# Expert 0's rows through its selection matrix and a turn, late routing work, and another seating of the experts

## What was changed

Expert 0's rows are first multiplied in the other order (selection matrix stationary, 512 columns of rows moving), copied to `gate`, then turned into `xg` with transposes. The part of the routing on VectorE that the spans need is a function of its own, `route_late`, called behind expert 0's gate clip; the first span's matrices are built behind `wpick`, and the span is gathered behind expert 0's down product instead of behind its up product. Seats 5 and 6 get small experts, and the eight largest sit on 7, 10, ..., 28.

```diff
--- before.py
+++ after.py
@@ -1591,14 +1591,14 @@
                                          "row_s", "left_s", "spot_s", "gath_t", "gath_s", "rows_d"))
             sq_s, sum_t, mean_s, log_s, rs_s = norm
             seat_s, SEAT0 = exp_s, 1
-            GROUPS, OWN_GROUPS = 2 * NSPAN, 2
+            GROUPS, OWN_GROUPS = 2 * NSPAN, 4
             IN_BRANCH = 'taken only where the loop count is below NSPAN'
             SEAT_BANK, BEGIN_BANK = 6, 4
             BUILD0 = 9 * 16 + NC
             built_s = hm_s
 
             def group_banks(x, i):
-                k = (0, 6 if isinstance(i, int) else 2)[x]
+                k = 2 * x
                 return ps[:, k:k + 2, :].rearrange("p a (c n) -> p (a c) n", n=SPAN)
 
             def route_pool(pool):
@@ -1639,9 +1639,12 @@
                     act.wait_ge(hr_t, tau + 1)
                     nc.scalar.activation(r(h2h[0:n, tau, :]).rearrange("p (a b) -> p a b", a=2),
                                          ps[0:n, 2 * tau:2 * tau + 2, :], ACT.Copy).then_inc(hr_s, 1)
+                for a in range(2):
+                    act.wait_ge(gath_t, a + 1)
+                    nc.scalar.activation(gate[:, a, :], ps[:, a, :], ACT.Copy).then_inc(gath_s, 1)
                 for x in range(2):
-                    act.wait_ge(gath_t, x + 1)
-                    nc.scalar.activation(xg[:, 4 * x:4 * x + 4, :], ps[:, x, :].rearrange("p (c n) -> p c n", n=CAP),
+                    act.wait_ge(gath_t, 2 + x + 1)
+                    nc.scalar.activation(xg[:, 4 * x:4 * x + 4, :], ps[:, 2 + x, :].rearrange("p (c n) -> p c n", n=CAP),
                                          ACT.Copy).then_inc(gath_s, 1)
 
             def keep_span(act, i):
@@ -1683,15 +1686,27 @@
                     last = nc.tensor.matmul(ps[:, SEAT_BANK, 3 * E:4 * E], ones[0:n, :], sel[0:n, tau, :], start=tau == 0, stop=tau == 2)
                 last.then_inc(rank_t, 1)
                 pe.wait_ge(hr_s, NTILE)
+                pe.wait_ge(spot_s, 1)
+
+                def own_rows(rows, tau, a, first, last):
+                    return nc.tensor.matmul(ps[:, a, :], r(S_own[tau]), r(rows[:, tau, HALF * a:HALF * a + HALF]), start=first, stop=last)
+
+                pe.wait_ge(left_s, 1)
+                for rows, tau in ((h2h, 0), (h2h, 1), (h2l, 0)):
+                    for a in range(2):
+                        own_rows(rows, tau, a, (tau, rows is h2h) == (0, True), False)
                 pe.wait_ge(left_s, NTILE)
-                pe.wait_ge(spot_s, 1)
+                for a in range(2):
+                    own_rows(h2l, 1, a, False, False)
+                    own_rows(h2h, 2, a, False, True).then_inc(gath_t, 1)
+                flat_rows = gate[:].rearrange("p a n -> p (a n)")
                 for x in range(2):
+                    pe.wait_ge(gath_s, x + 1)
                     for c in range(4 * x, 4 * x + 4):
-                        last = gather_chunk(ps[:, x, CAP * (c % 4):CAP * (c % 4) + CAP], c, S_own)
+                        last = nc.tensor.transpose(ps[:, 2 + x, CAP * (c % 4):CAP * (c % 4) + CAP], adjacent(flat_rows, c), ident[:])
                     last.then_inc(gath_t, 1)
-                    if x == 0:
-                        pe.wait_ge(seat_s, SEAT0 + 2)
-                        nc.tensor.matmul(ps[:, SEAT_BANK, 0:3 * E], ones[0:E, :], table, start=True, stop=True).then_inc(rank_t, 1)
+                pe.wait_ge(seat_s, SEAT0 + 2)
+                nc.tensor.matmul(ps[:, SEAT_BANK, 0:3 * E], ones[0:E, :], table, start=True, stop=True).then_inc(rank_t, 1)
                 pe.wait_ge(seat_s, SEAT0 + 3)
                 nc.tensor.matmul(ps[:, BEGIN_BANK, 0:E], ones[0:E, :], later, start=True, stop=True).then_inc(rank_t, 1)
 
@@ -1703,24 +1718,24 @@
 
             def gather_span(pe, i):
 
-                if isinstance(i, int):
-                    pe.wait_ge(gate_s, i + 1)
-                else:
-                    pe.wait_ge(hT_s, 3 * i + 3)
+                pe.wait_ge(hT_s, 3 * i + 3)
                 pe.wait_ge(spot_s, i + 2)
                 for x in range(2):
                     for c in range(4 * x, 4 * x + 4):
                         last = gather_chunk(group_banks(x, i)[:, c % 4, :], c, S_span)
                     last.then_inc(gath_t, 1)
-                if not isinstance(i, int):
-                    pe.wait_ge(gath_s, 2 * i + OWN_GROUPS + 1)
+                pe.wait_ge(gath_s, 2 * i + OWN_GROUPS + 1)
+
+            def choose(this):
+                return nc.vector.tensor_scalar(chosen[0:3 * E, :], ones[0:3 * E, 0:MID], expert_row[0:3 * E, bass.ds(this, 1)], None,
+                                               ALU.mult).then_inc(chosen_s, 1)
+
+            def over_e(a):
+                return a.unsqueeze(2).to_broadcast([P, NTILE, E])
 
             def route_vector(dve):
                 def link(ins):
                     order.link(dve, ins)
-
-                def over_e(a):
-                    return a.unsqueeze(2).to_broadcast([P, NTILE, E])
 
                 link(nc.vector.tensor_scalar(gw[:], SC2, 1.0, None, ALU.add))
                 link(nc.vector.tensor_tensor(gw[:], gw[:], n2w.unsqueeze(2).to_broadcast([P, NC, NSEQ]), ALU.mult))
@@ -1776,6 +1791,8 @@
                 ins.then_inc(spot_s, 1)
                 left(1)
                 left(2)
+                dve.wait_ge(row_s, P // E + 1)
+                choose(0)
                 dve.wait_ge(rank_t, 2)
                 nc.vector.tensor_reduce(cmax[:], ps[:, SEAT_BANK, 3 * E:4 * E], AX.X, ALU.max)
                 nc.vector.memset(narrow[:, E:E + 1], 0.0)
@@ -1818,6 +1835,11 @@
                     nc.vector.memset(first[:, b, E:E + 1], NPOS)
                     ins = nc.vector.tensor_scalar(first[:, b, 0:E], seat_begin[:], float(CAP * b), float(NPOS), ALU.add, ALU.min)
                 ins.then_inc(seat_s, 1)
+            def route_late(dve):
+                def link(ins):
+                    order.link(dve, ins)
+
+                ranks = ps[:, 7, 0:NTILE * E].rearrange("p (a e) -> p a e", a=NTILE)
                 dve.wait_ge(exp_s, 1)
                 link(nc.vector.tensor_tensor(wt[:], wt[:], sel[:], ALU.mult))
                 link(nc.vector.tensor_reduce(need[:], wt[:], AX.X, ALU.add))
@@ -1835,7 +1857,6 @@
                 for kb in range(NSPAN):
                     ins = nc.vector.tensor_scalar(spots[:, kb], p8[:, :, 0:TOPK], float(-1 - SPAN * kb), None, ALU.add)
                 link(ins)
-                build_first_span(dve)
                 dve.wait_ge(seat_s, SEAT0 + 4)
 
             def build_first_span(dve):
@@ -2021,9 +2042,6 @@
                     act.wait_ge(piece_t, PIECES * i + 4)
                     act.wait_ge(gate_s, i + 1)
                     nc.scalar.activation(sig[:], gate[:], ACT.Sigmoid, scale=ALPHA).then_inc(sig_s, 1)
-                    if first_of_pass and b == 0:
-                        keep_span(act, 0)
-
                     for k in range(2):
                         act.wait_ge(turn_t, 3 * i + k + 1)
                         act.wait_ge(hid_s, 3 * i + k + 1)
@@ -2032,6 +2050,8 @@
                     act.wait_ge(turn_t, 3 * i + 3)
                     act.wait_ge(hid_s, 3 * i + 3)
                     nc.scalar.activation(hT[:, 1], ps[:, 3, :].rearrange("p (j s) -> p j s", j=4), ACT.Copy).then_inc(hT_s, 1)
+                    if b == 0 and first_of_pass:
+                        keep_span(act, 0)
                     if b == 0 and not first_of_pass:
                         with act.If(e < NSPAN):
                             keep_span(act, nc.s_assert_within(e, 1, NSPAN - 1, skip_runtime_bounds_check_because=IN_BRANCH))
@@ -2219,8 +2239,6 @@
                         from_tokens(1, 2, blocks)
 
                     by_width(mine, b, up)
-                    if first_of_pass and b == 0:
-                        gather_span(pe, 0)
                     if not first_of_pass:
                         by_width(before, b, lambda blocks: last_pairs(i - 1, blocks, True))
 
@@ -2236,11 +2254,11 @@
                             product(i, 2, 4, blocks, lambda blk, c: hT[:, blk, c % 4, MID * (c // 4):MID * (c // 4) + MID], ready)
                         if not first_of_pass:
                             pe.wait_ge(comb_s, 4 * i)
-                        elif b == 0:
-                            pe.wait_ge(gath_s, OWN_GROUPS + 2)
                         turn_put(i, blocks)
 
                     by_width(mine, b, down)
+                    if b == 0 and first_of_pass:
+                        gather_span(pe, 0)
                     if b == 0 and not first_of_pass:
                         with pe.If(e < NSPAN):
                             gather_span(pe, i)
@@ -2330,12 +2348,14 @@
                     this = expert_at(dve, e)
                     if not start:
                         dve.wait_ge(piece_t, PIECES * i)
-                    nc.vector.tensor_scalar(chosen[0:3 * E, :], ones[0:3 * E, 0:MID], expert_row[0:3 * E, bass.ds(this, 1)], None,
```

(10 more changed lines are left out.)

## What the kernel has to compute

```python
def moe_ffn(xf, w_router, b_router, w_gate, b_gate, w_up, b_up, w_down, b_down):
    logits = xf @ w_router + b_router
    top_val, top_idx = lax.top_k(logits, TOP_K)          # 4 of 32
    top_w = jax.nn.softmax(top_val, axis=-1)
    ...
    def expert_block(args):
        xb, e = args
        gate = jnp.minimum(xb @ w_gate[e] + b_gate[e], 7.0)
        up = jnp.clip(xb @ w_up[e] + b_up[e], -7.0, 7.0)
        glu = gate * jax.nn.sigmoid(1.702 * gate)
        return ((up + 1.0) * glu) @ w_down[e] + b_down[e]
    ...
    y = zeros.at[tok_sorted].add(rows * w_sorted)
```

## Baseline

| what | value |
|---|---|
| time, median of 3 | 1691.54 us (1690.79 to 1693.17) |
| profiled execution | 1693.79 us, span 1692.0 us |
| TensorE busy | 1524.2 us (90%) |
| VectorE, ScalarE, GpSimd busy | 44%, 22%, 11% |
| mean granted TensorE clock | 0.957 |
| L2118 matmuls, each of gate, up, down | 672, 32 for a block of up to 64 rows |
| L2095 matmuls, each of gate, up, down | 1216, 64 for an expert |
| HBM read | 487.45 MB; 422 GB/s in most slices of 42.3 us from 761 us on |
| weight piece, issue to landing | 15.0 us (gate), 15.6 (up), 14.8 (down) |

### Its profile

One profiled execution on the slowest core, in us unless ns is written; L12 is line 12 of the kernel. 1 busy time (PEld: TensorE's weight loads), 2 busy tenths in 40 slices (PEclk: granted clock), 3 DMA queues, 4 the chain that ended last, 5 costly groups with the idle time before them and its releaser, 6 DMA issues.

```text
span 1692.0 us, 27361 instructions
## 1 busy us (share of the span) xinstructions
PE 1524.2 (90%) x10131; PEld 878.8 (52%) x10132; DVE 750.6 (44%) x1515; ACT 377.6 (22%) x765; POOL 181.4 (11%) x288
## 2 busy tenths in 40 slices
PE   5999999998899999678899999999999899888996
PEld 3676786964566776445544444334343434334344
DVE  2466343346430011645624536345363554535446
ACT  2354122120412000222311212112121221212113
POOL 2011211301004100144800000000000000000000
PEclk8999999999799999789999999999999999999998
DMA  9419216231185342199998999999999999999994
GB/s 337 157 65 283 100 50 219 81 112 50 50 262 208 114 176 108 54 397 404 422 422 329 422 374 422 422 422 422 390 423 422 422 421 422 422 422 422 422 422 200
DMA packets 115090, 494.69 MB, mean 292 GB/s; under 512 B 9947, under 2 KB 27548, under 8 KB 65831
## 3 DMA queue, kind: packets, MB, share of 16 engines
q1 hardware_dynamic: 113426, 493.64, 73.7%
q10 hardware_dynamic: 1608, 0.28, 0.1%
HBM read 487.45 MB, written 6.43 MB: 292 GB/s over the span
## 4 chain that ended last, share of the span: by engine, by line
PE 39%; DMA 7%; DVE 6%; issue 3%; POOL 2%; ACT 2%; DVEq 1%; ACTq 0%; SPq 0%
PE ps_moe L2118 26%; PE ps_moe L2095 5%; DMA ext<-in_w_gate 5%; PE ps_moe L1701 2%; DMA ring<-in_w_down 2%; DVE hid L2349 2%; PE ps_moe L2178 2%; POOL xs L1863 1%; PE ps_moe L2138 1%; POOL matrix L1874 1%; DVE yrow_b L2317 1%; PE ps_moe L2064 1%; DVE hid L2352 1%; PE ps_moe L2134 1%; PE ps_moe L2169 1%
## 5 line engine op out<-in xcount | busy, mean ns | idle before, releaser
L776 PE MATMUL ps_mix<-hT,ring 128*128 128x320 f32 x896 | 263.3, 446 | 9.7 <-DVE ring L1330 5.6
L776 PEld LDWEIGHTS ps_mix<-hT,ring 128*128 128x128 f32 x896 | 170.3, 195 | 89.3 <-issue 20.3
L2118 PE MATMUL ps_moe<-ring,hT_moe 128*64 128x512 f32 x672 | 151.9, 610 | 3.1 <-ACT hT_moe L2034 3.1
L2118 PE MATMUL ps_moe<-ext,xg 128*64 128x512 f32 x672 | 148.5, 599 | 4.2 <-issue 3.1
L2118 PE MATMUL ps_moe<-ring,xg 128*64 128x512 f32 x672 | 147.1, 594 | 0.0
L2349 DVE TENSOR_SCALAR hid<-ps_moe 128x256 f32<-128x256 f32 (+1 forms) x96 | 48.7, 507 | 149.9 <-PE ps_moe L2064 110.9
L2118 PEld LDWEIGHTS ps_moe<-ring,hT_moe 128*64 128x64 f32 x672 | 54.3, 141 | 93.1 <-issue 92.7
L2118 PEld LDWEIGHTS ps_moe<-ext,xg 128*64 128x64 f32 x672 | 48.1, 138 | 94.8 <-issue 92.9
L2326 DVE TENSOR_TENSOR work<-work,ps_moe 128x640 f32<-128x640 f32 x124 | 96.0, 814 | 1.0
L2095 PE MATMUL ps_moe<-ring,hT_moe 128*32 128x256 f32 x1216 | 76.9, 398 | 21.6 <-DMA ring<-in_w_down 12.4
L2118 PEld LDWEIGHTS ps_moe<-ring,xg 128*64 128x64 f32 x672 | 47.0, 137 | 91.1 <-issue 91.1
(11 more groups left out here) (424 smaller groups left out, 2172.6 us busy)
## 6 DMA issues: line engine op xcount, KB each, us to landing
ext<-in_w_gate SPq DMA_DIRECT2D x128, 1024.0 KB, 15.0
ring<-in_w_up SPq DMA_DIRECT2D x128, 1024.0 KB, 15.6
ring<-in_w_down SPq DMA_DIRECT2D x128, 1024.0 KB, 14.8
ring<-in_w_in SPq DMA_DIRECT2D x18, 2048.0 KB, 7.9
ring<-in_w_ada SPq DMA_DIRECT2D x12, 2048.0 KB, 8.5
ext<-in_state_gdn_rec SPq DMA_DIRECT2D x8, 512.0 KB, 7.4
out_rec_sample<-ext SPq DMA_DIRECT2D x8, 512.0 KB, 6.0
ring<-in_w_branch_b SPq DMA_DIRECT2D x2, 2048.0 KB, 8.2
```

The costliest lines, as they stand in the source:

```text
L776: last = nc.tensor.matmul(out, ring[:, place(i), k, P * j:P * j + P], rhs[:, k, :], start=k == 0, stop=k == NC - 1)
L2118: ends = [nc.tensor.matmul(ps[MID * a:MID * a + MID, bank + blk, :], lhs(blk, c), w[:, k, HALF * a:HALF * a + HALF], start=c == 0 and not ...
```

## Timing with the edit

The edit cost 0.51% of the run time.

The changed kernel takes 1699.53 us (median of 6, 1697.70 to 1707.66) beside 1691.88 us for the kernel before on the same chip (median of 6, 1685.25 to 1694.61). The ratio is 1.0051, 95% interval 1.0027 to 1.0074: slower by half a per cent.

What follows compares the result with a forecast made beforehand. TensorE and the weight DMA, one expert's buffer between them, were taken to limit in turn. Seat 7 at 900 + 484.5 for five cycles + 284.5 for ten last seats + 5 waiting + 23.5 tail = 1697.5, taken as 1697 us; range 1687 to 1705.

Steps and rivals of the forecast that it cites:

- the limits alternate: From expert 0 on, TensorE (51.0 us per large expert) and the weight DMA (29.8 us per expert) limit in turn.
- a full buffer stops the DMA: Above about 30 us of lead over TensorE the DMA stops: about 29 us of stalls in all, 17 before.
- A cycle of large, small and middle at 96.9 us: From seat 7, five cycles of three experts take 96.9 us each against 89.5 of DMA, so lead grows.
- Expert 1 starting 3.5 us earlier: At the start, the DMA starts 5.7 us earlier, but expert 1, behind span 0's gather, only about 3.5 us.
- some of the start would end in a full buffer: Of the earlier start of DMA (5.7 us) and expert 1 (about 3.5 us), some is lost to a full buffer.
- Seat 7 near 900 us with no lead left: Seat 7, the first large expert of the cycles, starts near 900 us with no DMA lead.
- TensorE's wait at seats 5 and 6: Before seat 7 starts, TensorE has waited about 8 us.
- The last ten seats at 289.5 us with 5 us of waiting: The ten seats after the five cycles: 3 x 89 + 17.5 us, plus about 5 us waiting for weights at the end.
- The tail of 23.5 us: The last term of the forecast's sum, added after the ten last seats: 23.5 us.
- The forecast time of 1697 us: Whole kernel: 1697 us, range 1687 to 1705; slower 0.58, same 0.25, faster 0.17.
- seats 5 and 6 burn the lead: Seats 5 and 6, now small experts, use up the DMA lead that the span builds had left.
- The strongest case for faster: Small experts behind small ones nearer 15 us, the start's 5.7 us kept, stalls still 17 us: 1686 us; faster 0.17.

## Looking back

### Why the prediction was right, and which of its steps missed

**The cause of the slower time.** It is the seating: put alone into the kernel before, it made that slower by a ratio of 1.0070 (1706.57 us beside 1692.97), and the new start alone gave 0.9985 with an interval that touches 1. An expert's weights take the DMA 29.8 us, and the buffer holds one expert's. From seat 7 to 21 the changed kernel runs five cycles of a large, a small and a middle expert. They take TensorE 96.5, 96.3, 95.2, 95.2 and 96.3 us against 89.5 us of DMA each, 32 us more in all; in the kernel before, the 14 seats from 5 to 18 took 422.6 us against 417. From the second large expert on the buffer is full, and the DMA, which otherwise runs at 422 GB/s, falls to 364, 391, 377, 359 and 392 GB/s over five large seats in a row. It loses 32.6 us over seats 5 to 31, where before it lost 18.4. In both kernels the arrival of the last weights sets the end, and it comes 10.6 us later counted from the start of the routing.

**What in the seating costs it: open in part.** With the large experts left on the same seats and the five middle ones moved to other gaps, each directly behind a large one, the kernel took 1694.51 us, a ratio of 1.0007 instead of 1.0051, and the DMA lost 26.2 us from seat 7 on instead of 32.5. So large experts on every third seat do not by themselves give the whole loss. That move spread the middle experts and also changed their order in the gap, and no run separates the two. A group of large, middle, small took 94.7 us on average there, a group of large, small, middle 95.9 here; five times the difference, 6.2 us, is all that the DMA lost less. By this estimate it is mostly the order, and not the spreading, that recovered the time. The DMA still lost 7.8 us more there than in the kernel before, so the closer large experts may account for a part of the loss.

**That the limits alternate and that a full buffer stops the DMA: held.** The forecast had 17 us of stalls before and 29 us after; by the windows over seats 5 to 30 the DMA lost 17.3 and 30.3, and with seat 31, where nothing is left to load, 18.4 and 32.6.

**A cycle of large, small and middle at 96.9 us: held to 1 us.** It measured 95.9 on average (900.0 to 1379.4, a fifth of it), so the five took 5.0 us less than forecast. The terms were 51.0, 20.5 and 25.4; the large seats took 49.4, 50.7 or 52.1, the small ones 18.9 or 20.5.

**Expert 1 starting 3.5 us earlier: missed.** Counted from the start of the routing its gate product came at 58.4 us, before at 57.6: 0.8 us later, though expert 0's came 5.1 us earlier. Seat 0 took 33.4 us instead of 27.6. The forecast made too little of the gather of span 0 behind the down product: it waits 1.7 us for its matrices, and its copy and the fetch of expert 1's rows, 3.8 us, now lie in the open behind it. The 3.8 us in which TensorE waits for nothing that the profile shows, behind expert 0's first product, are no part of it, as the kernel before has 3.9 us of the same kind in that seat. That some of the start would end in a full buffer was forecast, and the kernel with the new start and the old seating shows in its trace that all of it did. It took 0.9985 of the time of the kernel before and lost 12.4 us of DMA at seats 5 and 6 instead of 9.3, and 4.7 at seats 1 to 4 instead of 2.4.

**Seat 7 near 900 us with no lead left: right in place, and by luck in the number.** It started at 900.0, but in a run whose routing began 5.1 us earlier than in the run of before; counted from there it came 219.7 us on and the forecast had 214.6. TensorE's wait at seats 5 and 6 was put at 8 us. The two seats took 48.3 us, and two small experts with weights at hand take about 36 (18.9 at seat 5 in the kernel with the new seating alone, 17.0 at seat 24 here), so it was 12.

**The last ten seats at 289.5 us with 5 us of waiting: short.** They took 294.6 us (1379.4 to 1674.0). Seat 31 alone took 29.1 us, 28 of them set by the arrival of its weights, where a small expert with weights at hand takes 17: 12 us of waiting. The tail of 23.5 us came as forecast.

**The forecast time of 1697 us: near the measured 1699.53, in part by luck.** The forecast's sum is 1697.5 us, and the profiled span is 1697.5 too. But it counted from the kernel before, whose routing began at 685.4 us, so it had 1012.1 us from there to the end; measured were 1017.2. The late start of seat 7 (5.1 us) and the short last ten seats (5.1 us) cost 10.2 us, the faster cycles gave back 5.0, and an earlier start of the routing, in code that the change doesn't touch, gave another 5.1.

**That seats 5 and 6 burn the lead: right, but no cost.** With the same cycles and the two small experts at the end instead, the kernel took 1710.74 us, some 9 us more than the full change: the buffer was full at the first large expert, and the last three small ones each waited for weights.

**The strongest case for faster (1686 us, with the 5.7 us of the start kept and small experts behind small ones at 15 us): fell in both halves.** The start's gain was not kept, and a small expert behind a small one, with its weights at hand, took 17.0 us (seat 24).

### What to carry to other kernels

Where two engines alternate in being the limit and a buffer of one unit lies between them, sum both sides over each stretch of the order, not over the whole: the order with five cycles of 96 us against 89.5 in a row cost the DMA 32.6 us, where the same 32 experts in the old order cost it 18.4. An even spacing of the large items alone left the demand uneven. Look at the order within a group too: large, middle, small was 1.2 us shorter on average than large, small, middle. An earlier start of the transfers is worth only what the next full buffer leaves of it: of 5.3 us at expert 0, with the old seating, 2.2 were left at seat 5 and none at the end.

### What the runs showed of the hardware

The same down product of a large expert took 13.9 us at seat 13 and 16.3 at seat 10 of one run. The windows over seat 10, then over seat 13, show that the clock goes with it: the granted clock is 0.81 of full while TensorE waits between VectorE's parts of the hidden rows, and 0.50, the lower of its two levels (1.2 of 2.4 GHz), as the down product begins; over the same part of seat 13, with the same waits, it is 1.00.

```profile
1025.50:1031.00 5.50, 3.99 (x20) 2.20 (x18) 4.91 (x14) 1.36 (x3) 0.00 (x0) 0.81 1.00 416
1031.00:1035.00 4.00, 4.00 (x10) 1.27 (x12) 1.72 (x3) 0.00 (x0) 0.00 (x0) 0.50 0.70 293
...
1121.80:1127.00 5.20, 3.45 (x22) 2.05 (x18) 4.58 (x14) 1.36 (x3) 0.00 (x0) 1.00 1.01 422
1127.00:1131.00 4.00, 4.00 (x20) 1.62 (x21) 2.05 (x3) 0.00 (x0) 0.00 (x0) 1.00 0.98 410
```

Large seats came out at 49.4, 50.7 and 52.1 us with mean clocks of 1.00, 0.97 and 0.93, without an order that the seating would explain. Where TensorE sets the pace this goes into the time. The Trainium skill, "TensorE: Matmul & The Clock Gate", Part 1, says that the clock gate that follows the engine's activity has only two settings, 1.2 and 2.4 GHz; the 0.50 and 1.00 of these rows agree, and 0.81 is the mean over 5.5 us in which the clock fell from one to the other.

A small expert mostly costs 20.5 us directly behind a large one (18.9 behind the two slowest of the changed kernel) and 17.0 behind a small one, though its products are the same: behind its gate product TensorE waits until ScalarE and VectorE have read and split the rows of the large one (1142.1 to 1147.7), which the longer gate product of a middle expert hides for the most part. A large, middle, small order took 50.8 + 25.9 + 18.2 = 94.9 us from seat 7 on in the kernel with the middle ones moved, against 50.7 + 20.5 + 25.3 = 96.5 in the changed kernel.

The start of the routing lay between 676.6 and 688.1 us in the six profiled runs, in code that none of the kernels changes, so traces are to be compared from there and not from 0.
